# Decoder step: where the dilated samples wait for their new rows, and where the prompt's small transposes stand in the compression

**Profiler page.** How to read it: one execution, slowest core, us unless ns; L and a number is a source line. 1 busy time by engine, 2 the same in 40 slices (tenths; PEclk the granted TensorE clock), 3 DMA queues, 4 the chain that set the end, 5 groups by cost and what they waited for, 6 DMA issues and landing times. The chain is left out here.

```text
span 1845.2 us, 38751 instructions
## 1 busy us (share of the span) xinstructions
PE 1700.8 (92%) x16137; PEld 1491.4 (81%) x16137; DVE 1100.8 (60%) x1943; ACT 569.3 (31%) x1218; POOL 374.0 (20%) x477
## 2 busy tenths in 40 slices
PE   4999899998999988999988998787999999999997
PEld 1998889887999988999884555565987999998776
DVE  3214677777676346889965654563775544443456
ACT  1335433432322222443426755133634100000000
POOL 0000920000001332222124770444000000000600
PEclk8999999999999989999998999798999999999999
DMA  7446785463546886566457560787771233234231
GB/s 270 136 131 196 177 261 170 137 183 104 180 151 208 286 278 219 185 195 212 150 137 278 212 185 1 244 282 239 219 212 66 87 92 92 81 92 141 80 111 63
DMA packets 241283, 311.11 MB, mean 169 GB/s; under 512 B 41557, under 2 KB 192493, under 8 KB 235222
## 3 DMA queue, kind: packets, MB, share of 16 engines
q1 hardware_dynamic: 211862, 176.72, 31.2%
q0 software_dynamic: 29248, 131.93, 21.9%
HBM read 281.19 MB, written 79.61 MB: 196 GB/s over the span
## 5 line engine op out<-in xcount | busy, mean ns | idle before, releaser
L307 PE MATMUL inp_acc<-hh,inp_wh 128*128 128x272 f32 (+1 forms) x1072 | 335.4, 313 | 17.7 <-DVE inp_wl L279 14.6
L307 PE MATMUL inp_acc<-hl,inp_wh 128*128 128x272 f32 (+1 forms) x1072 | 311.9, 291 | 0.0
L307 PE MATMUL inp_acc<-hh,inp_wl 128*128 128x272 f32 (+1 forms) x1072 | 311.7, 291 | 0.0
L307 PEld LDWEIGHTS inp_acc<-hh,inp_wh 128*128 128x128 f32 (+1 forms) x1072 | 203.3, 190 | 32.6 <-DVE inp_wl L279 15.2
L307 PEld LDWEIGHTS inp_acc<-hl,inp_wh 128*128 128x128 f32 (+1 forms) x1072 | 203.9, 190 | 3.4 <-issue 3.1
L307 PEld LDWEIGHTS inp_acc<-hh,inp_wl 128*128 128x128 f32 (+1 forms) x1072 | 203.2, 190 | 0.4
L274 DVE CAST trk_wh<-trk_w 128x1024 fp32r<-128x1024 f32 x62 | 46.2, 745 | 179.8 <-PE trk_pz L288 124.2
L1444 PE MATMUL cmp_pH<-cmp_RTh,cmp_w1h 128*128 128x256 f32 (+3 forms) x512 | 149.8, 293 | 0.0
L279 DVE TENSOR_TENSOR inp_wl<-inp_w,inp_wh 128x1024 fp32r<-128x1024 f32 x64 | 77.4, 1209 | 120.4 <-ACT inp_wh L461 119.2
L1444 PE MATMUL cmp_pH<-cmp_RTl,cmp_w1h 128*128 128x256 f32 (+3 forms) x512 | 147.0, 287 | 0.0
L1444 PE MATMUL cmp_pH<-cmp_RTh,cmp_w1l 128*128 128x256 f32 (+3 forms) x512 | 146.8, 287 | 0.0
(11 more groups left out here) (602 smaller groups left out, 3745.3 us busy)
## 6 DMA issues: line engine op xcount, KB each, us to landing
trk_w<-in_w_ffn_dram SPq DMA_DIRECT2D x66, 512.0 KB, 3.9
out_dram<-in_cache_dil_dram POOLq DMA_DIRECT2D x64, 511.0 KB, 5.8
inp_w<-in_w_in_dram SPq DMA_DIRECT2D x63, 512.0 KB, 7.1
sdi_kv<-in_cache_dil_dram SPq DMA_DIRECT2D x288, 64.0 KB
ringA<-in_w_ada_dram SPq DMA_DIRECT2D x16, 1024.0 KB, 8.1
PT<-inp_o SPq DMA_DIRECT2D x58, 272.0 KB, 4.5
ada_wada<-in_w_ada_dram SPq DMA_DIRECT2D x8, 1024.0 KB, 11.3
out_dram<-in_cache_dil_dram POOLq DMA_DIRECT2D x16, 508.0 KB, 8.4
```

The source lines that it names most:

```text
L307: i = pe.matmul(out, l, r, start=(first and n == 0), stop=(last and n == 2))
```

**Old kernel.**

| | us |
|---|---|
| timed runs | 1850.84, 1854.48, 1857.25 |
| median | 1854.48 |
| span of the profiled execution | 1845.2 |
| TensorE busy | 1700.8 (92%) |
| VectorE busy | 1100.8 (60%) |
| ScalarE busy | 569.3 (31%) |

**Task.**

```python
def compress_rows(rows, w1, pe, w2):
    B, G, L, dk = rows.shape
    hid = lax.conv_general_dilated(rows.reshape(B * G, L, dk), w1, (CMP_STRIDE,), 'VALID',
                                   dimension_numbers=('NWC', 'WIO', 'NWC'))
    hid = jax.nn.gelu(hid + jnp.einsum('ld,ldh->h', pe, w1))
    return (hid @ w2).reshape(B, G, -1, dk)

def dilated_attend(q, kv, n_prefix, window, dil, slopes):    # kv: the cache, then the new rows
    offs = dil * jnp.arange(window // dil + 1)
    def block(q0):
        krow = n_prefix + q0 + jnp.arange(qb)[:, None] - offs[None, :]
        kvg = jnp.take(kv, jnp.maximum(krow, 0), axis=3)
        s = jnp.einsum('bqhd,bhqkd->bhqk', qblk, kvg[:, 0]) * (dk ** -0.5) - bias
        p, lse = masked_softmax(s, krow >= 0)
        o = jnp.einsum('bhqk,bhqkd->bqhd', p.astype(kv.dtype), kvg[:, 1])
```

**Change tried.** The wait of VectorE for the samples' new rows (24 transfers) moves from the first piece of the dilated attention to the place where the new rows are first read. SyncE issues the second piece of the caches ahead of the new rows rather than behind them. The transposes of the third, small half of unit w + 1 move from ahead of the products of unit w to the middle of them, behind the eighth of sixteen groups of three products.

```diff
@@ Compression.tensor
-        def turn(w):
+        def turn(w, halves):
             s, c = self.work[w]
             pe.wait_ge(self.got[w % self.NR], self.arrived(w))
-            k = self.mark[w]
-            for h in range(self.nhalf(s)):
+            k = self.mark[w] + 2 * halves[0]
+            for h in halves:
...
                 for n, (l, r) in enumerate(((hi, xh), (hi, xl), (lo, xh))):
                     i = pe.matmul(pH[:, w % 2, 0:nw], l, r, start=(q == 0 and n == 0), stop=(q == 15 and n == 2))
+                if q == 7 and w + 1 < len(self.work) and self.nhalf(self.work[w + 1][0]) == 3:
+                    turn(w + 1, (2,))
             i.then_inc(self.hd, 1)
...
-        turn(0)
+        turn(0, (0, 1))
...
-                turn(w + 1)
+                turn(w + 1, (0, 1))
@@ Dilated.sync
         self.load(sp, 0)
+        self.load(sp, 1)
         sp.wait_ge(self.zeroed, 1)
...
-        for i in range(1, len(self.order)):
+        for i in range(2, len(self.order)):
@@ Dilated.vector
-                if i == 0 and j == 0:
+                if i == 0 and k == self.NEW:
                     dve.wait_ge(self.loaded, 16 * (1 + 24))
```

**After the run.** The kernel now needs 0.98% less time.

| us | before | after |
|---|---|---|
| timed runs | 1850.01 to 1857.25 (5) | 1829.60, 1832.78, 1832.81, 1833.30, 1842.96 |
| median | 1853.46 | 1832.81 |
| span of the profiled execution | 1845.2 | 1841.2 |
| compression stage in it | 299.8 | 287.3 |

The ratio is 0.9902, with a 95% interval of 0.9875 to 0.9929: 18 us faster by the ratio, 20.6 by the medians.

A forecast was written before the change was run, and what follows sets the result against it. The prediction took TensorE to bound the compression stage, its waits there being for transposes' PSUM buffers not yet emptied by VectorE. Terms of 7 and 5 us gave 12: 1854.5 - 12 = 1842.5 us, range 1836 to 1850.

The forecast's parts named there:

- The cap: Compression tail: SyncE's back-to-back cache loads bring VectorE the last two pieces no sooner, so 5 us of 9.6 come back.
- The predicted way to the other side: Compression: earlier second cache piece delays a unit, TensorE stalls inside each last unit; some 8 us net loss, 1862; slower 0.03.
- the first term: Compression, TensorE's 7.13 us stall at 721.27 behind VectorE's wait for new rows: all 7 us back, TensorE full afterwards.
- the second term: Compression, mostly last four units: small transposes in mid-product remove TensorE's waits for PSUM buffers; 5 us of 9.6 back.

**Why the prediction was wrong in its size and right in its direction.**

The main cause of the measured gain is the moved wait, which gave back 9.7 us in the one unit of the compression that it had held up. The whole stage became 14.3 us shorter: 299.8 and 301.9 us in two profiles of the kernel before, 287.3, 287.5 and 284.8 in three of the changed one (means 300.8 and 286.5).

**The moved wait: named rightly, sized too small.** The prediction expected back the 7 us that TensorE stood still because VectorE, waiting for the new rows, did not empty the transposes' buffers, and nothing more. The stall is gone, and the wait moved alone shortens the unit in which it lay to 8.1 us, as in the whole change. But that unit took 17.5, 17.1 and 18.6 us in the three profiles that had the wait at its old place: 9.7 us on the mean above 8.1. The stalls in them were 7.1, 6.8 and 7.6 us, so 2.3, 2.3 and 2.9 us came on top. This part, left out of the sum, is the clock behind the stall. After 7.13 us without work TensorE ran the next 4.5 us at a granted clock of 0.50, its level of 1.2 GHz, and soon behind them it was back at 1.00, 2.4 GHz: 31 instructions in 6 us where 50 run without a stall. Alone the moved wait gave a ratio of 0.9927 (0.9902 to 0.9953).

**The small transposes in the middle of the products: sized about right.** The prediction expected 5 of 9.6 us, since SyncE's loads of the cache pieces would come no sooner in the tail. Nor did they, by much: VectorE began on the last two pieces at 947.7 and 956.3 us, against 948.2 and 957.3 before, and up to 908 us the units of the two profiles coincide within 0.1 us. The last five units, measured from projection to projection, took 56.7, 57.7 and 58.0 us with the small transposes ahead of the products, and 52.1, 54.4 and 51.4 in the changed kernel: 4.8 us on the mean. Alone they gave a ratio of 0.9971 (0.9950 to 0.9992), with five units in 52.9 us. The cap is shown too: when the changed kernel left out the load of one earlier cache piece, the five units took 45.9 us and VectorE's wait for the piece before the last was gone (4.2 to 6.2 us in three profiles of the changed kernel). Whether that row of loads is held by SyncE's issues or by the transport of the data was not tried.

**The predicted way to the other side.** The prediction feared that the second cache piece, issued earlier, would delay a unit, and that TensorE would stall within each of the last units. The second cache piece ahead of the new rows delayed no unit: all units between the third and the last five differ by at most 0.1 us between the first two profiles. TensorE did stall in mid-product, in one unit for 2.0 us and in two more profiles in two units for 2.9 us at most, but not in each of the last units.

**What the sum did not have.** The step that failed is the first term, all 7 us back and TensorE full afterwards: it measured 9.7, since the stall had cost a slow clock as well. With 4.8 for the second term that makes 14.5 us where 12 were forecast. It is not the whole miss. Over all runs of this study the kernel before takes 1852.3 us on the mean (55 runs) and the changed one 1834.8 (17 runs): 17.5 us, in place of the 20.6 between the first medians. These 1834.8 lie 7.7 us under the forecast: 2.2 because it started from 1854.5, the median of three runs; 2.5 by the terms; and 3.0 that are more than the two terms show. The other 2 us of the first median, 1832.8, lie in its few runs, with a scatter of 4 us each. So part of the distance to the forecast is the draw of the runs.

The 3.0 us are not settled. With the moved wait alone the kernel took 12.9 us less than the kernel before beside it (means of 10 and 27 runs, a standard error of some 1.6 us), while its stage of 292.1 us is 8.7 below the mean before; with the small transposes alone it took 4.8 us less. So the excess appears with the moved wait. The stages ahead of the compression end between 675.8 and 688.5 us in eight profiles, with the same instructions, and those behind it take 861.3 to 866.8. Their means are 1 and 2 us shorter in the changed kernel than in the kernel before, less than they scatter.

**Where the scatter comes from.** The window from 48 to 670 us lies in code that no kernel here changes. It is shown for the kernel before, the changed kernel in its slowest execution, and the changed kernel in another (us, busy times, then the granted clock):

```profile
48.00:670.00 622.00, 597.35 (x6997) 557.97 (x6998) 361.87 (x543) 214.72 (x401) 110.60 (x199) 0.98 0.61 186
```

```profile
48.00:670.00 622.00, 599.72 (x6935) 559.35 (x6936) 360.21 (x542) 212.33 (x396) 108.76 (x198) 0.96 0.60 180
```

```profile
48.00:670.00 622.00, 596.60 (x7021) 557.39 (x7022) 361.73 (x543) 214.60 (x401) 110.90 (x199) 0.99 0.61 186
```

At granted clocks of 0.98, 0.96 and 0.99 the stage that this window lies in ended at 679.8, 687.6 and 676.7 us. In the first pair of profiles this hid 7.9 us of a gain of 12.4 in the compression stage. A second execution of the kernel before had 0.97 in this window and ended the stage at 684.8. The Trainium skill, "TensorE: Matmul & The Clock Gate", Part 1 ("What's actually happening"), says that one kernel runs a different number of matmuls at the slow clock from run to run. These traces agree as far as they show it: two executions of one kernel had 0.98 and 0.97 in code that no one had touched, and ended it 5 us apart.

**What to carry to other kernels.**

A wait that is cheap for the engine that waits can cost another engine more than its own stall: count the stall and the slow clock behind it, here 9.7 us for a stall of some 7.1 (means of three profiles). Put a wait at the first read of its data, and look for who queues behind it. Compare stages, not spans: of a gain of 12.4 us in one stage, a pair of profiles showed 4.0 in the spans, as a stage that nobody touched ran at a lower clock in one of them.

**What the runs showed of the hardware that was not expected.**

The same instructions ahead of the change ended anywhere from 675.8 to 688.5 us in eight profiled executions, and went with the granted clock of that stretch (0.96 to 0.99). SyncE took 634 ns (median) for each of the 288 issues of a 64 KB cache load in the kernel before, so that 16 of them fill 10 us, more than a unit's 8.
